# New places in the instruction order for weight sums, token sums and first-unit takes in the four fast feed-forward stages

### What is the reference?

```python
def swiglu(h, w_gu, w_down):
    g, u = jnp.split(h @ w_gu, 2, axis=-1)
    return (jax.nn.silu(g) * u) @ w_down

# stages 2, 4, 5 and 7 of the kernel (F2, F4, F5, F7)
x = x + 0.5 * swiglu(rmsnorm_2(x, ffn1_norm[l]), ffn1_w_gu[l], ffn1_w_down[l])
...
x = x + 0.5 * swiglu(rmsnorm_2(x, ffn2_norm[l]), ffn2_w_gu[l], ffn2_w_down[l])
```

### Which lines change?

Only offsets change. Low weight parts after `up_a` and after `down` come later in the list; so do the takes of the first units out of PSUM (`l_a`, `l_b`), the third token scaling (`t2`), and the high and low parts of the tokens. The adding DMAs (`added`) come earlier by 1.178 units of the plan, the half sum on GpSimd (`sum2`) later by 0.878, the one on VectorE (`sum4`) earlier by 0.811.

```diff
 F_PLACE = {
-    "up_a": (3.95, 0.748), "up_b": (5.508, 0.6), "a12": (1.524, 1.16), "s3": (2.56, 1.112), "s1": (0.816, 1.059),
-    "s4": (0.914, 0.851), "down": (4.727, 1.966), "rms_x": 3.5, "rms_wide": 7.2, "l_a": -1.195, "l_b": -2.762,
-    "l_bent": 0.255, "l_mul": 0.964, "l_high": 2.084, "l_low": 2.689, "t0": 10.2, "t1": 14.64, "t2": 17.992,
-    "t3": 25.511, "t_sums": 0.379, "t_high": 3.495, "t_low": 3.783, "added": -12.868, "sum2": -9.398, "sum4": 1.573,
+    "up_a": (3.95, 1.308), "up_b": (5.508, 0.6), "a12": (1.524, 1.16), "s3": (2.56, 1.112), "s1": (0.816, 1.059),
+    "s4": (0.914, 0.851), "down": (4.727, 2.209), "rms_x": 3.5, "rms_wide": 7.2, "l_a": 0.189, "l_b": -1.557,
+    "l_bent": 0.255, "l_mul": 0.964, "l_high": 2.084, "l_low": 2.689, "t0": 10.2, "t1": 14.64, "t2": 18.225,
+    "t3": 25.511, "t_sums": 0.379, "t_high": 3.501, "t_low": 4.323, "added": -14.046, "sum2": -8.52, "sum4": 0.762,
```

### Where does the old version spend its time?

One profiled execution on the slowest core, in us unless ns is written; L12 is line 12 of the kernel. 1 busy time (PEld: TensorE's weight loads), 2 busy tenths in 40 slices (PEclk: granted clock), 3 DMA queues, 4 the chain that ended last, 5 costly groups with the idle time before them and its releaser, 6 DMA issues.

```text
span 2769.7 us, 40602 instructions
## 1 busy us (share of the span) xinstructions
PE 2726.4 (98%) x15808; PEld 2347.2 (85%) x15808; DVE 1818.5 (66%) x2803; ACT 1287.7 (46%) x2192; POOL 523.7 (19%) x514
## 2 busy tenths in 40 slices
PE   8999999999999999999999999999999999999999
PEld 7788778788888898987778999888998787788988
DVE  7677666546467575755867566675765677784755
ACT  5445563322234353543744344543444676653533
POOL 1002232000003121101313212031220344241211
PEclk9999999999999999999999999999999999999999
DMA  5213104232222564631124555444652101234743
GB/s 179 67 62 94 46 27 151 90 101 98 92 90 87 144 162 135 169 109 50 35 99 130 130 167 132 135 130 126 168 139 95 49 20 43 73 99 138 193 117 112
DMA packets 112782, 296.52 MB, mean 107 GB/s; under 512 B 12624, under 2 KB 14672, under 8 KB 112336
## 3 DMA queue, kind: packets, MB, share of 16 engines
q1 hardware_dynamic: 90864, 250.80, 27.6%
q0 software_dynamic: 21152, 42.08, 9.2%
q10 hardware_dynamic: 576, 1.05, 0.1%
HBM read 291.78 MB, written 2.10 MB: 106 GB/s over the span
## 4 chain that ended last, share of the span: by engine, by line
PE 86%; DVE 8%; issue 3%; POOL 2%; ACT 2%; DMA 0%; SPq 0%; ACTq 0%; POOLq 0%; DVEq 0%
PE ps L505 84%; DVE WL L516 3%; PE ps L508 2%; DVE SC L528 1%; POOL SC L516 1%; DVE SC L516 1%; ACT WH L513 1%; ACT HH L513 0%; DVE X L516 0%; DMA WF<-wall 0%; POOL WF L516 0%; DVE B L516 0%; DVE TQ L516 0%; ACT SC L513 0%; DVE TP L516 0%
## 5 line engine op out<-in xcount | busy, mean ns | idle before, releaser
L516 DVE TENSOR_TENSOR WL<-WF,WH 128x1024 fp32r<-128x1024 f32 (+4 forms) x625 | 734.0, 1187 | 322.7 <-ACT WH L513 318.6
L513 ACT ACTIVATE WH<-WF 128x1024 fp32r<-128x1024 f32 (+4 forms) x625 | 580.8, 942 | 612.3 <-PE ps L505 587.3
L505 PE MATMUL ps<-HH,WH 128*128 128x512 f32 (+1 forms) x1104 | 440.7, 399 | 16.1 <-DVE HL L528 11.7
L505 PE MATMUL ps<-HL,WH 128*128 128x512 f32 (+1 forms) x1104 | 431.2, 391 | 0.0
L505 PE MATMUL ps<-AH,WH 128*128 128x512 f32 x880 | 342.9, 390 | 0.0
L505 PE MATMUL ps<-AL,WH 128*128 128x512 f32 x880 | 342.7, 389 | 0.0
L505 PE MATMUL ps<-HH,WL 128*128 128x512 f32 (+1 forms) x1104 | 341.4, 391 | 0.0
L505 PE MATMUL ps<-B,WH 128*128 128x256 f32 x1632 | 300.2, 284 | 2.3 <-DVE WL L516 2.0
L516 POOL TENSOR_TENSOR SC<-SC 128x256 f32<-128x256 f32 (+2 forms) x92 | 117.1, 1280 | 959.5 <-DVE SC L528 954.7
L551 POOL DMA_DIRECT2D WF<-wall x136 | 131.2, 973 | 785.6 <-DMA WF<-wall 759.1
L505 PEld LDWEIGHTS ps<-HH,WH 128*128 128x128 f32 (+1 forms) x1104 | 207.6, 188 | 64.4 <-DVE WL L516 10.5
(11 more groups left out here) (322 smaller groups left out, 4747.7 us busy)
## 6 DMA issues: line engine op xcount, KB each, us to landing
WF<-wall SPq DMA_DIRECT2D x313, 512.0 KB, 3.7
WF<-wall SPq DMA_DIRECT2D x253, 256.0 KB, 3.0
WF<-wall POOLq DMA_DIRECT2D x136, 256.0 KB, 4.2
WF<-wall SPq DMA_DIRECT2D x40, 384.0 KB, 3.7
X<-xT POOLq DMA_DIRECT2D x8, 256.0 KB, 3.7
outT<-X POOLq DMA_DIRECT2D x8, 256.0 KB, 2.3
WF<-wall SPq DMA_DIRECT2D x4, 288.0 KB, 11.8
LT<-late POOLq DMA_DIRECT2D x1, 1152.0 KB, 5.4
```

The lines of the kernel that those rows point to most:

```text
L505: return self.real.matmul(o, l, r, start=start, stop=stop, skip_group_check=True)
L513: return self.real.activation(o, i, func, bias=bias, scale=scale, accum_out=accum_out)
L516: return self.real.tensor_tensor(o, a, b, op) if self.real is not None else Uncounted()
```

### How fast was the old version?

| | us |
|---|---|
| median of 3 runs | 2771.98 |
| lowest, highest | 2765.19, 2772.78 |
| the profiled execution | 2771.58 |
| its span | 2769.7 |
| PE busy | 2726.4 (98%) |
| PE weight load busy | 2347.2 (85%) |
| DVE (VectorE) busy | 1818.5 (66%) |
| ACT (ScalarE) busy | 1287.7 (46%) |
| POOL (GpSimd) busy | 523.7 (19%) |

### What did the forecast say?

TensorE was taken as the bound, with only its waits to win: 6 to 7.7 us of waits and 1.6 us of clock, some returning, about 8.5 us less, so 2763.5 us, range 2757 to 2771.

### Did it help?

The kernel now needs 0.6% less time.

| | before | after |
|---|---|---|
| median, us | 2770.64 (4 runs) | 2754.33 (4 runs) |
| lowest, highest | 2765.19, 2772.78 | 2752.09, 2756.36 |
| ratio, 95% interval | | 0.994 [0.9927, 0.9953] |
| span of the profiled execution | 2769.7 | 2754.4 |
| PE busy | 2726.4 | 2720.6 |

TensorE's instructions are the same in number and order, so all of it is time in which TensorE waited, or ran at its lower clock.

A forecast was written before the change was run, and what follows sets the result against it.

The forecast's parts named there:

- That the wait is such a chain, and where it starts: F4: TensorE's 1.96 us wait starts at GpSimd's late adding DMAs; half sum 3.8 us earlier, VectorE's sum 2.5 us earlier.
- That 6 to 7.7 us of waits would go, as the same loop gives some back in the third unit: Four fast stages: most of four waits of nearly 2 us go, 6 to 7.7 us, some returning in the third unit.
- That the swap in the down projection gives nothing, as its instructions lie behind TensorE with slack: Down projection: swapping residual additions and low parts lies behind TensorE with slack, so it brings nothing.
- That the clock is worth 1.6 us in one stage: F4: the granted clock of 0.96 over 40 us behind the wait is worth another 1.6 us if it stays up.
- That the adding DMAs might hold up the token sums and the later takes make a new wait: Every stage: DMAs delay token sums, later takes free PSUM late, new wait of 3 us or so; 2784 us; slower 0.06.
- That the later takes give nothing: First units' takes out of PSUM: moved later, they lie behind TensorE with slack and bring nothing.

### Why the kernel became faster, and by nearly twice as much as forecast

The forecast was 2763.5 us, 8.5 us less, with a range of 2757 to 2771. Measured: 2754.33 us against 2770.64, 16.3 us less.

**The main cause.** In each of the four fast feed-forward stages TensorE waited 1.8 to 2.0 us for the low part of the second fast unit's summed weights, at the end of a chain of GpSimd, VectorE, the DMA queue, GpSimd, ScalarE and VectorE. Sending the first unit's two adding DMAs ahead of the last token sums, where GpSimd had been idle for 5.83 us, and placing VectorE's weight sum one step earlier removes those waits but for 0.4 us in one stage. With these two offsets alone the kernel took 2758.77 us, a ratio of 0.9966 [0.9953, 0.9979], with the waits for low weight parts at 3.6 instead of 11.0 us. Either alone gave about half of that: the DMAs 0.9979 and waits of 0.8 to 1.0 us, the weight sum 0.9983 and waits of 1.2 to 1.5 us.

The share of these two is plainest with the clock taken out, that is with one minus the recorded clock, times the span, subtracted from each time (the clock has three digits, 2.8 us a step, so single runs are rough). The means are then 2759.9 us for the kernel before (23 runs), 2750.8 us with the two offsets (5 runs) and 2748.8 us for the changed kernel (4 runs): about 9 of 11 us.

**That the wait is such a chain, and where it starts: right.** The half sum on GpSimd came 3.7 us earlier against the token sums (forecast 3.8), VectorE's sum 2.1 us earlier (forecast 2.5), and the wait of 1.96 us was gone. The Trainium skill's page "Perfetto Trace Analysis", section "Optimization Strategy", tells the reader to find the gaps on the engine that matters and the instruction whose update ends them; followed back link by link, the trace agrees, the first link lying about 18 us ahead of the gap's end (the adding DMAs issued at 1472.23, TensorE going on at 1490.04).

**That 6 to 7.7 us of waits would go, as the same loop gives some back in the third unit: a little too small.** 8.2 us of waits for low weight parts went (11.0 to 2.8): the four long ones, 7.7 us, as a whole, and 0.5 us of shorter ones. No wait came in the third unit of F4, the stage whose time line was followed. In the two middle stages three waits of at most 0.4 us are left, 1.0 us in all.

**That the swap in the down projection gives nothing, as its instructions lie behind TensorE with slack: wrong, and the step that failed.** At the end of the last down projection VectorE and ScalarE have no slack: in the last three steps they go round in 4.40 us while TensorE needs 4.08 us for a piece, and at the end of F5 the next product needs their last tile. With the low weight part behind the addition instead of ahead of it, that tile is done 1.1 us sooner (3.54 instead of 4.67 us from TensorE's last down product to the addition's start), and TensorE waits 1.2 instead of 2.0 us. In eight profiles of eight kernels, all five with the old place waited 2.0 to 2.1 us and then had a granted clock of 0.91 over 20 us, all three with the new place waited 1.2 us and had 1.00. That is 0.8 us of waiting and 1.7 us of clock, 2.5 us where the forecast had nothing. Adding the swap to the other two offsets took the kernel from 2758.77 to 2755.23 us (0.9966 to 0.9931, the intervals apart by 0.0004); taking it out of the changed kernel gave 2757.95 us (0.9952 against 0.9940, intervals overlapping). With the clock taken out as above, adding it gave 1.4 us (2750.8 to 2749.4) and taking it out cost nothing (2748.8 and 2748.3), so the times bear out the 0.8 us only within their scatter (standard errors of these means 0.4 to 1.1 us). What they show beyond 2.5 us is clock that the traces do not tie to the swap. The forecast had no row for the slack: VectorE's busy share of 66% over the span does not show it, and the two periods were not compared in the one stretch where a stage ends on VectorE.

**That the clock is worth 1.6 us in one stage: too small.** The stretch at the lower clock behind F4's wait did go (0.96 to 1.00 over 40 us, 1.6 us), as did the one at the end of F5. A third, also 1.7 us, went at 225:236 us, in code that did not change and with the same waits there: that part of the gain is luck. In the two profiles the clock makes 5.1 us, of which 3.4 lie behind waits that the change shortened. Over all runs, one minus the recorded clock, times the span, averages 9.6 us for the kernel before (23 runs), 8.3 us with the two offsets (5 runs) and 5.5 us after (4 runs). That puts about 4 of the 15 us between the mean times on the clock. How much of these 4 us is the change's stays open.

**What adds up to the difference.** Between the two profiled executions lie 15.3 us. The waits for low weight parts make 8.2, the end of F5 2.5 (0.8 of waiting, 1.7 of clock) and the clock behind F4's wait 1.7: 12.4 us, against 8.5 forecast. Another 2.1 us went in code that the change does not touch (0.4 at the kernel's start, 1.7 of clock at 225:236), and 0.8 us are not accounted for.

**That the adding DMAs might hold up the token sums and the later takes make a new wait: did not come.** In the changed kernel GpSimd had issued both DMAs and still waited 4.17 us for the input of the last token sums, and no wait of TensorE for a low weight part in these stages was longer than 0.4 us.

On the levels of that clock, the Trainium skill's page "TensorE: Matmul & The Clock Gate", section "What's actually happening", says that the gate passes either all or half of the 2.4 GHz pulses by how busy the engine has been. The traces agree in this: behind the wait of 2.03 us successive 512-column products started 0.43 us apart, and 0.23 us apart ahead of it, so the 0.91 and 0.96 are mixtures of the levels 1.2 and 2.4 GHz.

**That the later takes give nothing: right, as far as it was tested.** With the DMAs, the weight sum and the swap alone the kernel took 2755.23 us (0.9931 [0.9914, 0.9949]), no slower than with everything (0.9940 [0.9927, 0.9953]): the later takes of the first units, the token parts and the low parts behind `up_a` bring nothing that can be measured once the rest is there. With the DMAs left late, everything else together still brought the kernel to 2759.01 us, against 2764.9 us with the weight sum alone; the waits for low weight parts fell from 9.0 to 6.5 us there, so the takes or the parts moved with them may help a chain that is still too long. That was not run apart from the swap.

### What carries over to other kernels?

A wait at the engine that bounds the kernel may start on an engine that is idle for most of the time: GpSimd was busy for 19% here, and two DMA issues standing behind work that had not been ready cost TensorE about 1 us a stage by themselves (1.8 to 2.0 us of waiting became 0.8 to 1.0). Where a stage ends, compare the period of each engine with that of the bounding one in that stretch (4.40 against 4.08 us), not its share of the whole span: arrears of a third of a microsecond a step come due at once when the next stage needs the last tile. And put the work that the next stage needs ahead of the work that has slots to spare.

### What was not expected of the hardware?

A wait of 2.0 us at the end of F5 was followed by a half-rate stretch in all five profiles with it, and one of 1.2 us in none of three; but of the four waits of 1.8 to 2.0 us in the fast stages of the kernel before, in the one profile of it, only F4's was (0.96 over 40 us; the 40 us around each of the other three had 1.00, among them a wait of 2.0 us in F7). The length of a wait alone does not tell whether the clock falls behind it.
